# Own-token matmuls turned round: weights stationary, features on partitions, high and low parts in one stream

## What was changed

All the own-token matmuls but the last projection (`ffo2`), z and C take a new form, `features_unit`: a 128x128 block of weights is stationary, the own tokens move, high and low parts side by side in one matmul of 2 x 74 columns for `wh`, and the high part alone for `wl`. The result has features on partitions, in two halves (high and low tokens), which VectorE adds up; units are groups of one to three blocks of 128 features. The transposes `qt`, `mt`, `tx`, `ht` go, and that of the kept tokens; one back to tokens ahead of `ffo2` (`h1t`) comes in, and the norm ahead of the second feed-forward is summed by TensorE (`nsum`). All 24 tiles of q and both gates stand among V, the 16 of the ssm branch among the heads, which are scheduled by pairs with four buffers `pr` in place of two.

```diff
-WIDE = 512
+WIDE, ROW = P, 512
+THREES = [range(0, 3), range(3, 6), range(6, 8)]
+ENDING = [range(0, 3), range(3, 6), range(6, 7), range(7, 8)]
+HIDDEN = [range(m, min(m + 3, FFT)) for m in range(0, FFT, 3)]
+FILLS = [(1, 1)] * 6 + [(1, 0)] * 2
...
-OWN_TILES = [(kind, c, i) for kind, c in (("q", 0), ("q", 1), ("ga", 0)) for i in range(KT * WIDE // SLOT)]
-V_AND_OWN = [tile for m in range(KT) for tile in (OWN_TILES[2 * m - 4:2 * m - 2] if m >= 2 else []) + [("V", m, 0)]]
+OWN_TILES = [(kind, m, 0) for kind in ("q", "ga", "gs") for m in range(KT)]
+V_AND_OWN = [tile for m in range(KT) for tile in (OWN_TILES[4 * m - 8:4 * m - 4] if m >= 2 else []) + [("V", m, 0)]]
...
-LATE_FIRST = AT["ga", 1]
+LATE_FIRST = AT["bs", 0]
...
+    for i in range(0, HEADS, 2):
+        one, two = FILLS[i // 2]
+        steps.append(("score", i))
+        steps.extend([("vt", KT - 1)] if i == 0 else [("turn", i - 2)])
+        steps.append(("exp", i))
+        fill_in(one)
+        steps.extend([("score", i + 1), ("scale", i)])
+        if i:
+            steps.append(("turn", i - 1))
+        steps.append(("exp", i + 1))
+        fill_in(two, [("scale", i + 1)])
+        if i:
+            give(i - 2)
...
+                elif kind in BLOCKS:
+                    n, ms = blocks_of(i)
+                    sums = added[:, sum_at(i), 0:n, :]
...
+                    dve.tensor_reduce(sums, in_blocks(i), axis=mybir.AxisListType.X, op=ALU.add).then_inc(free, 1)
...
+            def features_unit(i, n):
...
+                out = ps[:, at:at + 2 * OWN].rearrange("p (a t) -> p a t", a=2)
+                for k in range(KT):
...
+                    if kk:
+                        pe.matmul(out[:, 0, :], wl[:, s, k * P:(k + 1) * P], x[:, 0, :], start=False, stop=False)
+                        ins = pe.matmul(out, wh[:, s, k * P:(k + 1) * P], x, start=False, stop=last)
+                    else:
+                        pe.matmul(out, wh[:, s, 0:P], x, start=True, stop=False)
+                        pe.matmul(out[:, 0, :], wl[:, s, 0:P], x[:, 0, :], start=False, stop=False)
```

More of the change, by code:

```diff
@@ L70 @@
 PARTS = [(0, 6), (6, 6), (12, 6), (18, 4)]
-WIDE = 512
-CHUNKS2 = [(c, min(WIDE, FF - c)) for c in range(0, FF, WIDE)]
-HALVES = D // WIDE
+WIDE, ROW = P, 512
+CHUNKS2 = [(c, WIDE) for c in range(0, FF, WIDE)]
+HALVES = D // ROW
 YROWS = [(0, 64), (64, OWN)]
@@ L120, with group_of @@
 EMPTIED_BY = {"ffa": "dve", "ffb": "dve", "ffo": "dve", "dtf": "dve", "x": "dve", "B": "dve", "C": "act", "z": "act",
-              "K": "dve", "V": "dve", "q": "act", "ga": "act", "gs": "act", "ba": "dve", "bs": "dve", "wo": "dve",
-              "ffa2": "act", "ffb2": "dve", "ffo2": "dve"}
-OWN_TILES = [(kind, c, i) for kind, c in (("q", 0), ("q", 1), ("ga", 0)) for i in range(KT * WIDE // SLOT)]
-V_AND_OWN = [tile for m in range(KT) for tile in (OWN_TILES[2 * m - 4:2 * m - 2] if m >= 2 else []) + [("V", m, 0)]]
+              "K": "dve", "V": "dve", "q": "own", "ga": "own", "gs": "own", "ba": "own", "bs": "own", "wo": "own",
+              "ffa2": "own", "ffb2": "own", "ffo2": "own"}
+OWN_TILES = [(kind, m, 0) for kind in ("q", "ga", "gs") for m in range(KT)]
+V_AND_OWN = [tile for m in range(KT) for tile in (OWN_TILES[4 * m - 8:4 * m - 4] if m >= 2 else []) + [("V", m, 0)]]
+def group_of(kind, m):
+    return next(g for g, blocks in enumerate(BLOCKS[kind]) if m in blocks)
 def list_units():
@@ L137, in add, with add_group @@
         tiles.extend((kind, n, i, nk, width) for i, nk in enumerate(nks))
[L139 to L147, removed]
+    def add_group(kind, g, rows=KT):
+        of = [(m, i) for m in BLOCKS[kind][g] for i in range(rows // KT)]
+        units.append(Unit(kind, g, range(len(tiles), len(tiles) + len(of)), (KT,) * len(of), P, EMPTIED_BY[kind]))
+        tiles.extend((kind, m, i, KT, P) for m, i in of)
     for p, (f0, nt) in enumerate(PARTS):
@@ L165, in list_units @@
             add("K", 0)
-            add("C", 0, width=WIDE)
+            add("C", 0, width=ROW)
     for m in range(EARLY_K, KT):
         add("K", m)
[L169 to L183, removed]
+    at, base = {}, len(tiles)
+    for t, (kind, m, i) in enumerate(V_AND_OWN):
+        at.setdefault((kind, m if kind == "V" else group_of(kind, m)), []).append(base + t)
+        tiles.append((kind, m, i, KT, P))
+    for (kind, n), of in sorted(at.items(), key=lambda u: ("V", "q", "ga", "gs").index(u[0][0]) * KT + u[0][1]):
+        units.append(Unit(kind, n, of, (KT,) * len(of), P, EMPTIED_BY[kind]))
+    for kind, rows in (("bs", 2 * KT), ("ba", KT), ("wo", KT)):
+        for g in range(len(BLOCKS[kind])):
+            add_group(kind, g, rows)
+    for g in range(len(HIDDEN)):
+        add_group("ffa2", g)
+        add_group("ffb2", g)
     for c in range(HALVES):
-        add("ffo2", c, FFT, WIDE)
+        add("ffo2", c * ROW // WIDE, FFT, ROW)
     return units, tiles
@@ L217, in count_emptied @@
 def count_emptied():
-    done, out = {"act": 0, "dve": 0}, []
+    done, out = {"act": 0, "dve": 0, "own": 0}, []
     for u in UNITS:
@@ L285, in unit @@
         steps.extend(sides)
[L287 to L295, removed]
     def in_parts(kind, n, at, mid, sides=()):
@@ L389, in make_schedule, with give @@
     last = late.pop()
+    def give(i):
+        steps.append(("give", i))
+        if (i + 2) % (HEADS // HALVES) == 0:
+            steps.append(("ot", (i + 2) // (HEADS // HALVES) - 1))
     after = [[("conv2",) + last, ("S", b - 1), ("Sown", b - 1)], [("Tb", b, 0), ("Tb", b, 1), ("T", b, 0), ("T", b, 1), ("Y", b - 1), ("YT", b - 2)],
@@ L394, in make_schedule @@
         unit("K", m, after[m - EARLY_K])
-    in_v = {0: after[KT - EARLY_K], 4: [("qt", 0)], 6: [("qt", 1)]}
-    for kind, n, j in V_AND_OWN:
+    in_v = {0: after[KT - EARLY_K]}
+    for kind, n, _ in V_AND_OWN:
         if kind == "V":
@@ L399, in make_schedule, with fill_in @@
             continue
-        i = AT[kind, n]
+        blocks = BLOCKS[kind][group_of(kind, n)]
+        i, j = AT[kind, group_of(kind, n)], n - blocks[0]
         splits(UNITS[i].tiles[j] + 1 + AHEAD)
         steps.append(("unit", i, j))
-        if j == len(UNITS[i].nks) - 1:
+        if n == blocks[-1]:
             steps.append(("evac", i))
[L406 to L418, removed]
+    fill = [(g, j) for g in range(len(THREES)) for j in range(len(UNITS[AT["bs", g]].nks))]
+    def fill_in(n, between=()):
+        for _ in range(n):
+            g, j = fill.pop(0)
+            u = AT["bs", g]
+            splits(UNITS[u].tiles[j] + 1 + AHEAD, 1, between)
+            between = ()
             steps.append(("unit", u, j))
@@ L421, in fill_in @@
                 steps.append(("evac", u))
[L423 to L437, removed]
+        steps.extend(between)
@@ L444, in make_schedule @@
[L444 to L451, removed]
@@ L452, in make_schedule @@
-    steps.append(("trs", 1))
+    steps.append(("turn", HEADS - 2))
+    fill_in(1)
+    steps.append(("turn", HEADS - 1))
+    fill_in(len(fill))
+    give(HEADS - 2)
+    for g in range(len(ENDING)):
+        unit("ba", g, [("mhi", g)])
+    for g in range(len(ENDING)):
+        unit("wo", g, [("x2", g)])
+    for g in range(len(HIDDEN)):
+        unit("ffa2", g, (), {0: [("nsum",)] if g == 0 else [("h2", g - 1)], 1: [("h1t",)] * (g == 1)})
+        unit("ffb2", g)
+    unit("ffo2", 0, (), {1: [("h2", len(HIDDEN) - 1)]})
@@ L453, in make_schedule @@
+    unit("ffo2", ROW // WIDE, [("tsq", 1)], {3: [("tsq", 0), ("tpart",)], 8: [("ygain",)], 9: [("warm",)]})
+    steps.append(("trs",))
     steps.append(("end",))
@@ L532, in build_program @@
         with ExitStack() as s:
[L533 to L537, removed]
+            gates = sb("gates", [P, 2 * KT, OWN], F32, s)
+            added = sb("added", [P, 2, MOST, OWN], F32, s)
+            mg = sb("mg", [P, KT, OWN], F32, s)
+            sq2 = sb("sq2", [P, KT, OWN], F32, s)
+            rs2 = sb("rs2", [P, OWN], F32, s)
+            htok = sb("htok", [P, D], F32, s)
+            sqj = sb("sqj", [P, ROW], F32, s)
         with ExitStack() as s:
-            sb("past_z", [P, 6 * GW], F32, s)
+            sb("past_z", [P, 7 * GW], F32, s)
             vx = sb("vx", [P, 2, STREAM], F32, s)
@@ L653, in build_program @@
         hi_ready, rest_dve, rest_pool, w_used = sem("hi_ready"), sem("rest_dve"), sem("rest_pool"), sem("w_used")
-        emptied = {"act": sem("act_emptied"), "dve": sem("dve_emptied")}
+        emptied = {"act": sem("act_emptied"), "dve": sem("dve_emptied"), "own": sem("own_emptied")}
         v_turned, v_added = sem("v_turned"), sem("v_added")
@@ L662, in build_program @@
         xhi_ready, x_ready, a_ready, gated = sem("xhi_ready"), sem("x_ready"), sem("a_ready"), sem("gated")
[L663 to L666, removed]
+        own_kept, cols_given, cols_ready = sem("own_kept"), sem("cols_given"), sem("cols_ready")
+        c_turned, c_in, qz_ready = sem("c_turned"), sem("c_in"), sem("qz_ready")
```

(222 more changed lines are left out.)

226 lines of the change are left out of this document (75 added, 151 removed).

## What the kernel has to compute

```python
h = h + 0.5 * swiglu(rmsnorm(h, norm_ffn1), ffn1_w_in, ffn1_w_out)
proj = rmsnorm(h, norm_mix) @ w_in          # z, xBC, dt, q, k, v, forget, gate_ssm, gate_attn
o_ssm = ssm_branch(z, xbc, dt, ...)         # 2048 features
o_attn = fox_attend(q, k_all, v_all, ...)   # 16 heads of 64
merged = (sigmoid(g_ssm) * (o_ssm @ w_br_ssm)
          + sigmoid(g_attn) * (o_attn @ w_br_attn))
h = h + merged @ w_out
h = h + 0.5 * swiglu(rmsnorm(h, norm_ffn2), ffn2_w_in, ffn2_w_out)
y = rmsnorm(h, norm_final)                  # D_MODEL 1024, D_FF 2816
```

## Baseline

| before | |
|---|---|
| time, median of 3 runs | 951.14 us (950.47 to 952.76) |
| the profiled execution: time / span of its slowest core | 953.38 / 951.6 us |
| PE busy | 928.8 us, 98% |
| PE weight loads busy | 841.9 us, 88% |
| VectorE busy | 610.0 us, 64% |
| ScalarE busy | 478.5 us, 50% |
| DMA share and rate, 760 to 800 us | 0.97, 320 GB/s |
| DMA share and rate, 880 to 920 us | 1.00, 328 GB/s |
| mean granted TensorE clock | 0.993 to 0.999 of full speed |

### Its profile

The page is one execution under the profiler, slowest core; times in us unless marked ns, Lnnn a source line. Parts: engine busy times, 40 slices in busy tenths (PEclk is TensorE's granted clock), DMA queues, the critical chain, the costliest instruction groups (busy, mean ns, idle before and its releaser), DMA issues.

```text
span 951.6 us, 17216 instructions; the slowest of 8 cores (946.6 to 951.6 us)
## 1 busy us (share of the span) xinstructions
PE 928.8 (98%) x7015; PEld 841.9 (88%) x7015; DVE 610.0 (64%) x859; ACT 478.5 (50%) x753; POOL 82.0 (9%) x98
## 2 busy tenths in 40 slices
PE   7999999999999999998999999999999999999996
PEld 7999999999999999997989999999988766556663
DVE  5654434343444433887886888886575588989986
ACT  5332222222222221666657777774434477788865
POOL 0110011100110011310101111110300000000000
PEclk8999999999999999999999999999999999999999
DMA  8332322233322411446446453342374598899994
GB/s 238 111 96 89 112 89 79 70 119 98 94 70 84 123 56 45 142 134 167 162 115 217 152 171 103 121 116 74 89 156 140 171 318 281 239 332 327 330 328 148
DMA packets 43158, 145.25 MB, mean 153 GB/s; under 512 B 5540, under 2 KB 6324, under 8 KB 43080
## 3 DMA queue, kind: packets, MB, share of 16 engines
q1 hardware_dynamic: 41348, 139.74, 47.8%
q0 software_dynamic: 1488, 4.24, 1.9%
q10 hardware_dynamic: 244, 0.17, 0.1%
HBM read 141.96 MB, written 2.17 MB: 151 GB/s over the span
## 4 chain that ended last, share of the span: by engine, by line
PE 86%; DVE 5%; DMA 4%; ACT 3%; issue 2%; SPq 0%; DVEq 0%; ACTq 0%
PE ps L1556 63%; PE ps L1585 14%; DMA rawx<-w 3%; PE ps L1534 3%; DVE wl L1297 2%; PE ps L1728 2%; ACT wh L987 2%; PE ps L1776 1%; DMA h<-x 1%; PE ps L1805 1%; PE ps L1779 1%; PE ps L1718 0%; PE ps L1737 0%; DVE rs L1327 0%; PE ps L1735 0%
## 5 line engine op out<-in xcount | busy, mean ns | idle before, releaser
L1556 PE MATMUL ps<-xh,wh 128*128 128x264 f32 (+1 forms) x1360 | 281.6, 288 | 4.0 <-DVE xl L1309 4.0
L1297 DVE TENSOR_TENSOR wl<-raw,wh 128x1024 fp32r<-128x1024 f32 (+2 forms) x189 | 231.0, 1231 | 82.9 <-ACT wh L987 81.4
L1556 PE MATMUL ps<-xh,wl 128*128 128x264 f32 (+1 forms) x1360 | 278.0, 286 | 0.0
L1556 PE MATMUL ps<-xl,wh 128*128 128x264 f32 (+1 forms) x1360 | 277.8, 286 | 0.0
L987 ACT ACTIVATE wh<-raw 128x1024 fp32r<-128x1024 f32 (+2 forms) x189 | 188.7, 1006 | 132.8 <-PE ps L1556 108.7
L1556 PEld LDWEIGHTS ps<-xh,wh 128*128 128x128 f32 (+1 forms) x1360 | 213.1, 189 | 6.5 <-DVE xl L1309 4.7
L1556 PEld LDWEIGHTS ps<-xl,wh 128*128 128x128 f32 (+1 forms) x1360 | 211.4, 188 | 0.0
L1556 PEld LDWEIGHTS ps<-xh,wl 128*128 128x128 f32 (+1 forms) x1360 | 211.1, 189 | 0.0
L1297 DVE TENSOR_TENSOR wl<-rawx,wh 128x1024 fp32r<-128x1024 f32 x72 | 86.3, 1220 | 9.1 <-ACT wh L987 8.4
L987 ACT ACTIVATE wh<-rawx 128x1024 fp32r<-128x1024 f32 x72 | 75.0, 1055 | 11.9 <-PE ps L1585 5.7
L1407 DVE SCALAR_TENSOR_TENSOR cvt<-xp,par_s,cvt 128x528 f32<-128x528 f32 (+1 forms) x96 | 63.0, 656 | 22.9 <-ACT cvt L1084 20.7
(11 more groups left out here) (261 smaller groups left out, 1200.6 us busy)
## 6 DMA issues: line engine op xcount, KB each, us to landing
raw<-w SPq DMA_DIRECT2D x157, 512.0 KB, 4.8
rawx<-w SPq DMA_DIRECT2D x72, 512.0 KB, 11.1
raw<-w SPq DMA_DIRECT2D x24, 384.0 KB, 3.1
raw<-w SPq DMA_DIRECT2D x10, 256.0 KB, 2.8
vt<-vadd SPq DMA_DIRECT2D x5, 512.0 KB, 8.5
h<-x SPq DMA_DIRECT2D x3, 528.0 KB, 8.2
kT<-kadd SPq DMA_DIRECT2D x4, 296.0 KB, 6.2
sini_s<-sini POOLq DMA_DIRECT2D x8, 128.0 KB, 4.7
```

The source lines that it names most:

```text
L1297: dve.tensor_tensor(wl[:, t % SLOTS, 0:n], src, wh[:, t % SLOTS, 0:n].bitcast(F32), ALU.subtract).then_inc(rest_dve, 1)
L1556: ins = pe.matmul(bank(pair(i) + a, HALF, mrows), w[:, s, k * P:k * P + mrows], x[:, k, a * HALF:(a + 1) * HALF], start=k == 0 and w is wh ...
```

## Measured

The kernel now needs 15.7% more time.

The changed kernel takes 1105.47 us (median of 4 runs, 1091.15 to 1106.88) against 951.19 us before: a ratio of 1.157, 95% interval 1.146 to 1.168. It is slower by 154 us where 37 were forecast, and far outside the range. The ratio is of the fast runs alone (1091.15, 1104.86 and 1105.68 us), and the mean granted clock of their cores, 0.88 to 0.91, is that of the slow ones.

What follows compares the result with a forecast made beforehand. TensorE was taken to bound the kernel where the change acts. From 951 us, +40 for tiles priced by weight loads, -5 for transposes and +2 for dependences gave +37, so 988 us, range 958 to 1008.

Steps and rivals of the forecast that it cites:

- A tile goes by its 16 weight loads, 1.78 us: Own-token weight tiles in the new form: 16 loads at 0.111 us make 1.78 us a tile, against 1.38 before.
- The slope that I read from the records of the old loads: Weight loads on TensorE: records grow about 0.85 ns a column, so 128 columns hold the load path about 109 ns.
- 100 tiles at +0.40 us, +40 us, some 27 of it among V: q, both gates, both branches, w_out, 44 hidden tiles: +0.40 us each, +40 us; some 27 among V, where 12 tiles move in.
- the 5 us put down for the transposes: Transposes of q, merged, w_out, hidden and kept tokens go: some 46 at about 0.1 us, -5 us.
- New group-by-group dependences, less a relieved weight stream: +2 us.: At w_out and the second feed-forward: new group-by-group dependences, less a relieved weight stream, add 2 us.
- The other side: Loads mostly overlap: tile about 1.0 us, weight stream bounds the tail, about 935 us; faster by over 0.3% had chance 0.15.

## Looking back

### Why the forecast had the direction and not the size

The main cause of the 154 us: TensorE's clock falls to half (1.2 GHz) at the end of the heads or behind them, on five of the eight cores in two idle gaps at w_out, and the narrow matmuls that follow, bound by their weight loads, don't bring it back. On core 4 the span went from 946.6 us before to 1073.5 us after; with 23 wide matmuls, whose results are dropped, ahead of the last waits at w_out and again in the hidden layer's first tile, and nothing else changed, it was 991.0 us. So there 82.5 of 126.9 us are the clock (2.6 of them came ahead of the first filling) and 44.4 the rest: some 11 us of filling, and for the larger part the price of the weight loads at full clock. The slowest core takes 30 us more than core 4, as its clock is also at half for part of the heads and all of the attention branch, which take 17 and 13 us longer there than on core 4.

- **A tile goes by its 16 weight loads, 1.78 us.** Right. At full clock four new tiles take 7.10 us, loads starting every 0.111 us; and with 296 instead of 222 columns in each step four tiles took 7.11 us. The slope that I read from the records of the old loads gives 0.109 us; the sum used 0.111 without a source, so the last digit is luck. The Trainium skill, "TensorE: Matmul & The Clock Gate", section "LDWEIGHTS (loading the stationary operand)", puts a load at its columns divided by 1.2, in ns: by that an estimate of 107 for 128 columns, near the 111 of the full clock; at half the clock the traces have 213 ns, so there the measurement decides.
- **100 tiles at +0.40 us, +40 us, some 27 of it among V.** Right only as the price at full clock. Up to the first scores core 4 lost 25.3 us (24 tiles at 1.78 us less 12 at 1.38 are 26, not 27). With the gaps filled it ended 44.4 us over its span before: 12.4 by the end of the heads, 2.0 in the attention branch, 7.4 in w_out (5.5 of it the filling), 22.1 in the hidden layer (filling included), 0.5 behind it. Without some 11 us of filling that is near the 37 forecast; the 5 us put down for the transposes were not measured by themselves.
- **The step that failed: all 100 tiles were priced at the full clock's 0.111 us a load.** The clock of the kernel before was 0.99 throughout, and I carried it over. From the gaps on, loads start every 0.213 us and a tile takes 3.41 us; 90.0 us of core 4's loss lie in the hidden layer alone, where 22.1 remain with the clock full.
- **"New group-by-group dependences, less a relieved weight stream: +2 us."** This small term held the large one. The gaps themselves are 2.03 and 2.82 us at w_out on core 4, where TensorE had waited 1.0 us ahead of it before the change; what they cost is the clock of everything behind them. Before the change the matmuls there streamed 512 columns, and the mean granted clock was 0.99.
- **The other side, about 935 us if the loads overlapped.** It did not come: loads overlap the matmul before, but 0.111 us of load doesn't fit under 74 or 148 columns.

That the clock falls whenever nothing but the narrow stream is left, my first theory after the result, is refuted: with the gaps filled, the 43 hidden tiles behind the filling ran at full clock on all eight cores. Either level can hold under the same stream, and on most cores the gap and the wide burst choose between them: with the gaps left in and 20 wide matmuls put in a row into the hidden layer's second tile, seven of eight spans were 1009 to 1013 us, where the changed kernel has 1074 to 1104. The Trainium skill, "TensorE: Matmul & The Clock Gate", Part 1, on the clock gate, says that the gate is throttled by default and that activity releases it; the traces agree for the wide burst, and show 155 us of hidden layer, TensorE never idle, that did not release it.

What lets the clock fall is shown for the gaps at w_out and open beyond them. In the changed kernel two cores lost it beside a wait of 0.63 us, and one among narrow matmuls with no pause of over 0.2 us in the 9 us ahead; other cores kept it through the same waits. With the low weights against both halves of the tokens, three cores got it back without any added burst, and five did not.

What varies is which core is last. On the slowest core the clock also fell ahead of the first scores (5.3 us of waiting) and again in the heads; filling the first of these too gave five runs from 1000.79 to 1018.38 us; in the one that was profiled (1017.56 us) two cores still lost their clock beside waits of 0.63 us in the heads, and those two set the time. That part is shown as a place, not explained.

### What to carry to other kernels

Count weight loads as well as columns: with 128 columns of f32r weights stationary, a matmul that streams fewer columns than its load takes is paid at the load's price, and turning operands round to save columns can lose. Before trusting a sum at full clock, look at where TensorE will idle, for 2 us or, amid narrow work, for a few tenths, and at what follows the idle time: if it is narrow, load-bound work, the clock can stay at half until something wide comes. A row of wide matmuls with no use, in the gap or right behind it, is a cheap test of that, and here it gave back 70 to 78 us.

### What the runs showed of the hardware

- The granted clock has two levels under one and the same stream of 74- and 148-column matmuls: on core 4, 1.00 for the whole hidden layer with the gaps filled, 0.50 for the whole of it without; TensorE idled for 0.25 us in the first and never in the second.
- A load of 128 f32r columns starts every 0.111 us at full clock and every 0.213 us at half, whatever follows it (74 or 148 columns).
- Two 512-column matmuls in each narrow tile brought the clock back on four cores, 65 to 115 us later, and not on the other four; 20 in a row brought it back on all eight, on core 4 within the row (0.50 up to 891 us, 1.00 from 892; the row runs from 887.8 to 894.3).
- The clock fell on every core that came with it full to two gaps of 2.0 and 2.6 to 2.8 us between narrow matmuls: five cores of the changed kernel, eight with the low weights against both halves, seven with the late burst. Beside the same waits of 0.63 us it fell on some cores and not on others, and so beside idle times of 0.25 to 0.27 us.
